# Smaller refills of a weight ring at its first and last turns, and bias products moved within PE's order

### What does this kernel compute?

```python
def clamped_swiglu(h):
    x_glu, x_lin = h[..., ::2], h[..., 1::2]
    x_glu = jnp.minimum(x_glu, SWIGLU_LIMIT)
    x_lin = jnp.clip(x_lin, -SWIGLU_LIMIT, SWIGLU_LIMIT)
    return x_glu * jax.nn.sigmoid(SWIGLU_ALPHA * x_glu) * (x_lin + 1.0)
...
    def expert_block(args):
        xb, e = args
        hb = clamped_swiglu(xb @ w1[e] + b1[e])
        return hb @ w2[e] + b2[e]
...
        x = x + merged @ w_out[layer]
        hn = rmsnorm(x, norm2_g[layer])
        x = x + moe(hn, router_w[layer], router_b[layer], expert_w1[layer], expert_b1[layer],
                    expert_w2[layer], expert_b2[layer])
```

### Which lines change?

The second quad of expert 1 is refilled as single, single, pair; the first quad of expert 2 as four singles; its second quad as two pairs. For that the first turn of SyncE's refill loop is written out. The w1 quads of the last three experts (except the last expert's second, which was loaded in smaller pieces before) are loaded as pairs, and each pair has a semaphore of its own on which PE waits. These semaphores are those of the weight units of the first stage, used on. PE's bias product of the second matrix moves ahead of the turn of the hidden values, and the bias product of the next expert's first matrix to between that turn and the second product. The same bytes are loaded and the same products computed.

```diff
--- before.py
+++ after.py
@@ -46,6 +46,7 @@
 PIECES = {**{c: W1_ROWS for c in range(0, 8, W1_ROWS)}, **{c: W2_ROWS // 2 for c in range(8, 12, W2_ROWS // 2)}}
 GROUP = 4
 TURNS = NE // GROUP
+PAIRED = [CHUNKS * e + k for e in (NE - 3, NE - 2, NE - 1) for k in (0, 4) if (e, k) != (NE - 1, 4)]
 NLIST = 32
 NWIN = T // SLOTS
 PI_IN = 3.1415925
@@ -301,7 +302,7 @@
         in_tab = sem("in_tab")
         in_name = {n: sem("in_" + n) for n in
                    ("g1", "feats", "rows", "fw1", "fw2", "fw3", "b3", "fvec", "decay", "dft", "dbc", "qkg", "b1", "rw", "rb", "g2b", "b2")}
-        in_unit = [sem(f"in_unit{i}") for i in range(8)]
+        in_unit = [sem(f"weights_in{i}") for i in range(8)]
         unit_hi, unit_lo = sem("unit_rounded"), [sem(f"unit_rest{i}") for i in range(2)]
         tile_hi, tile_lo = sem("first_tile_rounded"), sem("first_tile_rest")
         uhi_ready = sem("u_rounded")
@@ -367,6 +368,12 @@
         out_dve, out_act, out_stored = sem("out_ready_dve"), sem("out_ready_act"), sem("out_stored")
         first_ld = [sem(f"first_w1_chunks{k}_{k + 1}_loaded") for k in (0, 2)]
         tail_ld = {4: sem("last_w1_chunks4_5_loaded"), **{k: sem(f"last_chunk{k}_loaded") for k in range(6, 12)}}
+
+        unit_loads = [sum(1 + (name[:2] == "au") for n, (name, _) in enumerate(UNITS) if n % 8 == i) for i in range(8)]
+        parts_of_quads = ["early", "third", "third_pair"] + [(n, k) for n in PAIRED for k in (0, 2)]
+        signals_of = {p: 3 if p == "third" else 1 for p in parts_of_quads}
+        part_ld = {p: (in_unit[i % 8], 16 * (unit_loads[i % 8] + sum(signals_of[q] for q in parts_of_quads[i % 8:i + 1:8])))
+                   for i, p in enumerate(parts_of_quads)}
         bank_full, glu_half, lin_half = sem("last_bank_full"), sem("last_glu_half"), sem("last_lin_half")
         sig_half, mid_half, hact_half, y_other = sem("last_sig_half"), sem("last_mid_half"), sem("last_hact_half"), sem("last_y_other")
 
@@ -565,23 +572,41 @@
             sp.wait_ge(b2_ready, 1)
             place_bias(b2p, b2cut, b2_placed)
 
-            for k in (0, 2):
-                sp.wait_ge(chunk_used, k + 2)
-                load_w1(sp, 1, 4 + k, 2, k, loads_of(NSLOT)[0])
-            with sp.Fori(0, TURNS - 1) as it:
-                for n in range(NSLOT + 4, NSLOT + 4 + GROUP * CHUNKS):
-                    if not begins(n):
-                        continue
-                    used = n - NSLOT + PIECES[n % CHUNKS] - 1
-                    wait_used(it * GROUP + used // CHUNKS, it * (GROUP * 10) + 10 * (used // CHUNKS), used % CHUNKS)
-                    sp.dma_start(slot_dst(n % NSLOT, n % CHUNKS),
-                                 chunk_src(it * GROUP + n // CHUNKS, n % CHUNKS)).then_inc(loads_of(n % 48)[0], 16)
-            for n in range((TURNS - 1) * GROUP * CHUNKS + NSLOT + 4, NCH - 8):
-                if not begins(n):
-                    continue
-                e, part = divmod(n - NSLOT + PIECES[n % CHUNKS] - 1, CHUNKS)
-                wait_used(e, 10 * e, part)
-                sp.dma_start(slot_dst(n % NSLOT, n % CHUNKS), chunk_src(n // CHUNKS, n % CHUNKS)).then_inc(loads_of(n % 48)[0], 16)
+            for k, count, done in ((4, 1, part_ld["early"][0]), (5, 1, loads_of(NSLOT)[0]), (6, 2, loads_of(NSLOT)[0])):
+                sp.wait_ge(chunk_used, k - 4 + count)
+                load_w1(sp, 1, k, count, k - 4, done)
+
+            def refill(it, n):
+
+                used = n - NSLOT + PIECES[n % CHUNKS] - 1
+                wait_used(it * GROUP + used // CHUNKS, it * (GROUP * 10) + 10 * (used // CHUNKS), used % CHUNKS)
+                sp.dma_start(slot_dst(n % NSLOT, n % CHUNKS),
+                             chunk_src(it * GROUP + n // CHUNKS, n % CHUNKS)).then_inc(loads_of(n % 48)[0], 16)
+
+            def refill_in_parts(n, parts_of):
+
+                for k, count, done in parts_of:
+                    e, part = divmod(n + k + count - 1 - NSLOT, CHUNKS)
+                    wait_used(e, 10 * e, part)
+                    load_w1(sp, n // CHUNKS, n % CHUNKS + k, count, (n + k) % NSLOT, done)
+
+            PER_TURN = GROUP * CHUNKS
+            for n in range(NSLOT + 4, NSLOT + 4 + PER_TURN):
+                if n == 2 * CHUNKS:
+                    refill_in_parts(n, [(k, 1, part_ld["third"][0]) for k in range(3)] + [(3, 1, loads_of(n)[0])])
+                elif n == 2 * CHUNKS + 4:
+                    refill_in_parts(n, [(0, 2, part_ld["third_pair"][0]), (2, 2, loads_of(n)[0])])
+                elif begins(n):
+                    refill(0, n)
+            with sp.Fori(1, TURNS - 2) as it:
+                for n in range(NSLOT + 4, NSLOT + 4 + PER_TURN):
+                    if begins(n):
+                        refill(it, n)
+            for n in range((TURNS - 2) * PER_TURN + NSLOT + 4, NCH - 8):
+                if n in PAIRED:
+                    refill_in_parts(n, [(k, 2, part_ld[n, k][0]) for k in (0, 2)])
+                elif begins(n):
+                    refill(0, n)
             for k in (4, 6, 7, 8, 9, 10, 11):
                 n = NCH - CHUNKS + k
                 e, part = divmod(n - NSLOT + (k == 4), CHUNKS)
@@ -1014,13 +1039,16 @@
                     mm = pe.transpose(tbk[:, i * P:(i + 1) * P], hact[:, b, (i % 2)::2], ident)
                 mm.then_inc(t_full, 1)
 
-            def second(pos, odd, c0, nth, count, turned, last=False):
+            def bias_of_y(pos, odd, count):
 
                 pe.wait_ge(y_used, count)
                 for h in range(2):
                     wd = h ^ odd
                     pe.matmul(ybk[h * 64:(h + 1) * 64, :], selB[:, pos, :], b2p[:, wd * 512:(wd + 1) * 512],
                               start=True, stop=False, skip_group_check=True)
+
+            def second(odd, c0, nth, turned, last=False):
+
                 pe.wait_ge(t_free, turned)
                 for m in range(4):
                     if last and m == 1:
@@ -1110,26 +1138,42 @@
             pe.wait_ge(pad_rows, 2)
             pe.wait_ge(b2_placed, 192)
 
-            def wait_last_chunk(k):
-
-                if k == 0:
-                    pe.wait_ge(loads_of(CHUNKS * 3)[0], 16 * (TURNS - 1) * loads_of(CHUNKS * 3)[1] + 16 * loads_of(CHUNKS * 3)[2])
-                elif k in tail_ld:
-                    pe.wait_ge(tail_ld[k], 16)
+            def in_pairs(e):
+
+                def wait_chunk(k):
+                    n = CHUNKS * e + k // 4 * 4
+                    if n not in PAIRED:
+                        if k in tail_ld:
+                            pe.wait_ge(tail_ld[k], 16)
+                    elif k % 2 == 0:
+                        pe.wait_ge(*part_ld[n, k % 4])
+                return wait_chunk
+
+            def refilled_in_parts(wait_chunk, waits):
+
+                def wait_part(k):
+                    wait_chunk(k)
+                    if k in waits:
+                        pe.wait_ge(*waits[k])
+                return wait_part
 
             def counts(it, j):
 
                 return [it * (16 * loads_of(CHUNKS * j + k)[1]) + 16 * loads_of(CHUNKS * j + k)[2] for k in range(CHUNKS)]
 
-            def hidden_of_next(it, j, final=False):
+            def hidden_of_next(it, j, last=False):
 
                 j1 = (j + 1) % GROUP
                 e1 = it * GROUP + (j + 2)
-                wait_chunk = wait_last_chunk if final else chunks_of(CHUNKS * j1, counts(it + (j + 1) // GROUP, j1))
-                bias_of_hidden(j1 % 2, e1, e1, final)
-                products_of_hidden(CHUNKS * j1, wait_chunk, it * 10 + (6, 8, 10, 13)[j], xg[:, j1 // 2, :, (j1 % 2) * SLOTS:(j1 % 2 + 1) * SLOTS], final)
-
-            def finish_expert(it, j):
+                wait_chunk = in_pairs(e1 - 1) if last else chunks_of(CHUNKS * j1, counts(it + (j + 1) // GROUP, j1))
+                if not last and j == 0:
+                    wait_chunk = refilled_in_parts(wait_chunk, {4: part_ld["early"]})
+                if not last and j == 1:
+                    wait_chunk = refilled_in_parts(wait_chunk, {0: part_ld["third"], 4: part_ld["third_pair"]})
+                products_of_hidden(CHUNKS * j1, wait_chunk, it * 10 + (6, 8, 10, 13)[j], xg[:, j1 // 2, :, (j1 % 2) * SLOTS:(j1 % 2 + 1) * SLOTS],
+                                   last and j == 2)
+
+            def finish_expert(it, j, before_last=False):
 
                 use = it * 10 + (3, 6, 8, 10)[j]
                 if j == 0:
@@ -1150,8 +1194,10 @@
                     gather(0, 1, use + 1, it * 2 + 3)
                     use = use + 2
                 e1 = it * GROUP + (j + 1)
+                bias_of_y(j % 2, j % 2, e1)
                 turn_hidden(use, e1)
-                second(j % 2, j % 2, CHUNKS * j, counts(it, j), e1, use + 1)
+                bias_of_hidden((j + 1) % 2, e1 + 1, e1 + 1, before_last)
+                second(j % 2, CHUNKS * j, counts(it, j), use + 1)
 
             with pe.Fori(0, TURNS - 1) as it:
                 for j in range(GROUP):
@@ -1159,12 +1205,13 @@
```

(12 more changed lines are left out.)

### Where does the old version spend its time?

The page is one execution under the profiler, slowest core; times in us unless marked ns, Lnnn a source line. Parts: engine busy times, 40 slices in busy tenths (PEclk is TensorE's granted clock), DMA queues, the critical chain, the costliest instruction groups (busy, mean ns, idle before and its releaser), DMA issues.

```text
span 1172.2 us, 14021 instructions
## 1 busy us (share of the span) xinstructions
PE 1058.1 (90%) x5790; PEld 511.5 (44%) x5790; DVE 342.2 (29%) x674; ACT 197.4 (17%) x300; POOL 29.2 (2%) x26
## 2 busy tenths in 40 slices
PE   5989899999999999898889888998899889888987
PEld 4867879853333333333333333333333333333332
DVE  4689665641212121121112111221122112121211
ACT  4535543441010001000100010001000100000001
POOL 2300001020000000000000000000000000000000
PEclk9989999999999999999999999999999999999999
DMA  6433548878999999999999999999999999999995
GB/s 218 138 101 108 180 130 276 339 290 364 428 430 429 429 430 429 436 430 429 432 432 430 430 429 430 429 430 429 430 433 433 430 430 432 432 430 429 430 421 231
DMA packets 45194, 435.22 MB, mean 371 GB/s; under 512 B 4938, under 2 KB 23467, under 8 KB 27949
## 3 DMA queue, kind: packets, MB, share of 16 engines
q1 hardware_dynamic: 44400, 433.12, 88.8%
q10 hardware_dynamic: 766, 1.70, 0.5%
HBM read 433.17 MB, written 1.05 MB: 370 GB/s over the span
## 4 chain that ended last, share of the span: by engine, by line
PE 59%; DMA 30%; DVE 6%; ACT 3%; issue 1%; SPq 0%; DVEq 0%; ACTq 0%
DMA ring<-in_expert_w 30%; PE ps L987 24%; PE ps L1042 12%; PE ps L1064 5%; ACT shared L1431 2%; PE ps L658 1%; PE ps L659 1%; PE ps L660 1%; PE ps L964 1%; PE ps L1008 1%; DVE slot_parts L453 1%; PE ps L937 1%; PE ps L865 1%; PE ps L866 1%; PE ps L867 1%
## 5 line engine op out<-in xcount | busy, mean ns | idle before, releaser
L987 PE MATMUL ps<-ring,shared 128*64 128x512 f32 x2048 | 452.8, 597 | 32.7 <-DMA ring<-in_expert_w 32.3
L987 PEld LDWEIGHTS ps<-ring,shared 128*64 128x64 f32 x2048 | 148.6, 138 | 317.5 <-issue 263.8
L1042 PE MATMUL ps<-ring,shared 128*64 128x512 f32 x1024 | 227.0, 595 | 11.2 <-ACT shared L1431 11.0
L1441 ACT ACTIVATE shared<-shared 128x512 f32<-128x512 f32 x31 | 19.5, 630 | 707.2 <-DVE shared L1869 707.2
L1042 PEld LDWEIGHTS ps<-ring,shared 128*64 128x64 f32 x1024 | 71.1, 137 | 147.6 <-issue 131.8
L1869 DVE TENSOR_SCALAR shared<-ps 128x512 f32<-128x512 f32 x31 | 21.4, 692 | 388.4 <-PE ps L987 388.4
L1882 DVE COPY shared<-ps 64x512 f32<-64x512 f32 x31 | 21.2, 682 | 325.2 <-PE ps L1042 325.2
L658 PE MATMUL ps<-u_parts,slot_parts 128*128 128x256 f32 x224 | 66.3, 296 | 8.0 <-DVE slot_parts L1551 3.9
L453 DVE TENSOR_TENSOR slot_parts<-ring,slot_parts 128x2048 fp32r<-128x2048 f32 x24 | 55.4, 2309 | 33.1 <-ACT slot_parts L1214 33.1
L660 PE MATMUL ps<-u_parts,slot_parts 128*128 128x256 f32 x224 | 64.8, 289 | 0.0
L659 PE MATMUL ps<-slot_parts 128*128 128x256 f32 x224 | 64.8, 289 | 0.0
(11 more groups left out here) (278 smaller groups left out, 795.3 us busy)
## 6 DMA issues: line engine op xcount, KB each, us to landing
ring<-in_expert_w SPq DMA_DIRECT2D x61, 4096.0 KB, 28.3
ring<-in_expert_w SPq DMA_DIRECT2D x67, 2048.0 KB, 30.2
ring<-in_w_in SPq DMA_DIRECT2D x17, 1024.0 KB, 5.9
ring<-in_expert_w SPq DMA_DIRECT2D x6, 1024.0 KB, 31.2
ring<-in_w_out SPq DMA_DIRECT2D x4, 1024.0 KB, 9.6
ring<-in_w_hyena_up SPq DMA_DIRECT2D x2, 1024.0 KB, 6.3
ring<-in_w_attn_up SPq DMA_DIRECT2D x4, 512.0 KB, 11.5
xh<-in_x SPq DMA_DIRECT2D x2, 512.0 KB, 3.8
```

The source lines that it names most:

```text
L987: mm = pe.matmul(hid[h * 64:(h + 1) * 64, b, :], cols[:, k, :], w[:, c * 512:(c + 1) * 512], start=False, stop=(k == 7), skip_group_check= ...
L1042: mm = pe.matmul(ybk[h * 64:(h + 1) * 64, :], lhs, w[:, kk, wd * 512:(wd + 1) * 512], start=False, stop=(f == 7), skip_group_check=True)
```

### What were the times without the change?

| what | value |
|---|---|
| time, median of 3 | 1173.85 us |
| profiled execution: its time, its span | 1174.18 us, 1172.2 us |
| granted clock of TensorE, mean | 0.991 |
| PE busy | 1058.1 us (90%) |
| DVE, ACT busy | 342.2 us (29%), 197.4 us (17%) |
| first products of the experts (L987), PE | 452.8 us |
| second products (L1042), PE | 227.0 us |
| PE idle ahead of L987 for weights | 32.3 us in 17 waits, the longest 2.5 us |
| transfers: bytes, mean rate over the span | 435.22 MB, 371 GB/s |

### Faster or slower?

The changed kernel took 1168.53 us, the median of five runs (1167.42 to 1169.95); the kernel before took 1175.7 us beside it (1173.32 to 1176.23). The two medians are 7.2 us apart.

The account below looks back on a forecast made before the run. The prediction took transfers of expert weights to bound the kernel from about 285 us to 1150 us; 3.5 (start) + 3.5 (pairs at the end) + 0.5 (bias products) - 0.5 (rate) = 7 us, so 1166.8 us, range 1163.0 to 1170.5.

Parts of the forecast that it names:

- the refill as singles closes a hole of 5 us at about 274 us: Start of the experts: with expert 2's first quad as singles, the stream goes on at about 273 instead of 278: 5 us.
- 1.5 us are lost again, when expert 3's first quad waits for expert 1's second product: At about 302.3 us the stream needs slots free only at 303.06 less 0.43; some 1.5 us lost, leaving 3.5 us.
- pairs leave 3.55 us of products behind the last landing in place of 7.09, worth 3.5 us: Last experts: loaded as pairs, only 3.55 us of products remain after the last landing, not 7.09; 3.5 us gained.
- moved bias products save 0.5 us behind the last wait and only lengthen waits elsewhere: Last expert or two: 0.4 us saved, 0.5 us in sum; elsewhere they only lengthen PE's waits for transfers.
- smaller pieces cost about 0.5 us of rate: Pairs and singles, over some 20 chunks: 418 GB/s against 430, about 0.5 us lost.
- The way to the other side: Last experts' 24 chunks and dry spell: 400 GB/s or a disturbed stream costs 5 us, eats tail gain; about 1175 us.

### Why was the prediction right, and where its steps missed?

**The main cause.** The stream of expert weights (403 MB at 430 GB/s) sets the end, so the time that is won is what the stream no longer stands idle at its start, and what PE no longer lags behind its last landings. The first refills in singles and pairs alone gave 2.8 us (ratio 0.9976, 0.9967 to 0.9986), the pairs of the last three experts alone 2.6 us (0.9978, 0.9969 to 0.9987); added up 5.4 us of the 6.2 us measured (ratio 0.9947, 0.9935 to 0.9958), and the rest is within the intervals. That the start counts fully was shown by dose: with the refill of expert 2's first quad held back 14.0 us, the landing 800 us later came 13.95 us later and the kernel took 15.5 us longer. The moved bias products alone gave nothing (ratio 1.0, 0.9991 to 1.0009).

**The whole.** Forecast were 7 us less than 1173.85 us, 1166.8 us with a range of 1163.0 to 1170.5 us; measured were 1168.53 us and a gain of 6.2 us. The range held the time, which lay 1.7 us above the likeliest value. Part of that is the starting point: in the runs beside the changed kernel, the kernel before took 1175.7 us. Counted from the first gather of the experts to the end, the two profiles are 7.1 us apart: 4.1 us by the supply, 2.5 us by the pairs and 0.4 us by the bias products behind the last landing.

**Step: the refill as singles closes a hole of 5 us at about 274 us.** It held in place and nearly in size. In the first 35 us from the first gather of the experts the transfers moved 349 GB/s in place of 294, which is 1.93 MB or 4.5 us at 430 GB/s. After, the first 35 us and the next:

```profile
247.17:282.17 35.00, 33.78 (x190) 15.06 (x192) 12.22 (x30) 7.87 (x11) 4.27 (x2) 1.00 0.90 349
282.17:317.17 35.00, 33.67 (x178) 12.29 (x176) 6.30 (x17) 1.81 (x3) 0.00 (x0) 1.00 1.01 426
```

The kernel before, the same two stretches from its first gather:

```profile
245.32:280.32 35.00, 33.23 (x188) 15.01 (x190) 12.22 (x30) 7.86 (x11) 4.26 (x2) 1.00 0.75 294
280.32:315.32 35.00, 33.12 (x176) 12.26 (x174) 6.29 (x17) 1.80 (x3) 0.00 (x0) 1.00 1.01 433
```

**Step: 1.5 us are lost again, when expert 3's first quad waits for expert 1's second product.** This term was too large. In the second 35 us, in which that quad is issued, the transfers moved 426 GB/s in place of 433: 0.6 us were lost. No standstill came. In the trace after, the quad is issued at 304.5 us and lands 13.5 us later, where its 4.2 MB take 9.75 us at 430 GB/s; the pair ahead of it (issued at 293.0 us, 15.3 us to landing) lands only at 308.3 us. The stream still had work when the quad came. The forecast let twelve chunks be through at 302.3 us, which is about 304.1 us in this profile, where the experts begin 1.85 us later, because it counted 2.44 us for each from a start at 273 us. It left out the time from issue to landing (the first single took 5.6 us) and the lower rate of the first singles (328 GB/s from 275 to 280 us). Over both stretches the supply kept 3.7 us of headway, and 4.1 us at the landing at 1058.47 us, where 3.5 us were forecast. With the first refills alone, however, it was 2.9 us and, at the landing, 2.5 us, so the 3.5 us of the forecast lie between the two kernels.

The time from issue to landing fits the Trainium skill, "DMA: Bandwidth & Descriptors", section "Anatomy of one DMA — SWDGE (gpsimd) path", which gives a fixed cost of about 2.0 us on top of the bytes. This case's trace agrees, though its transfers are issued by SyncE: the quad that the kernel before issues at 277.6 us, into a stream that had moved nothing since 275 us, landed after 12.1 us, 2.35 us above the 9.75 us of its bytes.

**Step: pairs leave 3.55 us of products behind the last landing in place of 7.09, worth 3.5 us.** The mechanism was right, the size too large: 2.5 us with the pairs alone (109.0 us behind the landing near 1060 us, the last one before the last three experts, against 111.5). The whole change has 3.0 us here, but 0.4 us of them are the bias products: from that landing to the last one that the chain waits for it is 83.2 us in both kernels, and from there to the end 25.8 us with the pairs alone and 25.3 us in the whole change. What the forecast overlooked: once PE is nearer, the next landing becomes the limit. Ahead of the change, nothing behind 1119.12 us waited for weights; after it the chain waits until 1141.68 us for a pair of the last expert, which had been loaded as a pair before too. PE after, at those two places:

```profile
1117.22 3.65 PE L1012 MATMUL ps<-ring,shared 128*64 128x512 f32 x16 [0.59 <-DMA ring<-in_expert_w]
...
1141.73 7.09 PE L1012 MATMUL ps<-ring,shared 128*64 128x512 f32 x32 [0.67 <-DMA ring<-in_expert_w]
```

These two waits, 1.3 us, are what is left behind the landing near 1060 us. In the kernel before there is one, of 2.54 us:

```profile
1119.16 7.09 PE L987 MATMUL ps<-ring,shared 128*64 128x512 f32 x32 [2.54 <-DMA ring<-in_expert_w]
```

**Step: moved bias products save 0.5 us behind the last wait and only lengthen waits elsewhere.** The first half held, the second only in part: 0.42 us behind the last wait in the trace with them alone, and no difference in the time. Of the 13 us that PE's chain saved elsewhere, only 3.6 us became longer waits (35.9 us in place of 32.3); most of the rest went into the first products, which took 10.1 us more (462.9 us in place of 452.8) at a mean granted clock of 0.979 in place of 0.991, which the forecast did not have. A possible 1.0 to 1.4 us more of headway beside the mended start was not foreseen either, and only single traces speak for it.

**Step: smaller pieces cost about 0.5 us of rate.** No run shows this term. The three slices from about 1050 to 1140 us have 427, 427 and 425 GB/s; the kernel before has 429, 430 and 421 there, the same on average.

**The way to the other side**, that pairs and singles would run at 400 GB/s and eat the gain, did not come about: from 1145 to 1150 us the rate was 419 GB/s, and 418 before.

### What carries over to other kernels?

When a stream of transfers sets the end and its middle is full, look for the last moment at which it runs dry and for what PE still has to do behind its last landings: here a hole of 5 us at 275 us, in a kernel of 1175 us, was worth 2.8 us at the end by itself (1.6 to 3.9 us). Split a refill where the stream would stand idle until the last of its slots is free, and split the last loads where PE waits for a whole piece. Saving work on an engine that waits for the stream gives almost nothing by itself: 13 us less in PE's chain changed the time by less than 1.1 us.

### What did the runs show of the hardware that was not expected?

TensorE's clock was granted at half rate more often in the kernels with moved bias products, in which PE had less to do and waited longer. With the moved bias products alone, the mean granted clock was 0.979 to 0.985 in 11 runs, and 0.982 to 0.987 in five runs of the whole change, against 0.987 to 0.991 in 31 runs of the kernel before. In the traces the loss comes right behind some of the waits for weights of about 2 us and more: behind two of nine in the kernel before, and behind eight of 14 with the moved bias products alone. Six more groups of 32 products at 1.7 us more each are the 10.1 us by which its first products took longer. The kernel before, PE by line and the windows around one of them:

```profile
701.09 7.04 PE L987 MATMUL ps<-ring,shared 128*64 128x512 f32 x32
710.15 8.78 PE L987 MATMUL ps<-ring,shared 128*64 128x512 f32 x32 [2.02 <-DMA ring<-in_expert_w]
```

```profile
700.00:708.00 8.00, 8.00 (x40) 2.53 (x36) 3.62 (x13) 0.00 (x0) 0.00 (x0) 1.00 0.99 424
708.00:710.10 2.10, 0.13 (x2) 0.00 (x0) 0.00 (x0) 0.00 (x0) 0.00 (x0) 1.00 0.99 421
710.10:713.50 3.40, 3.35 (x12) 1.06 (x14) 0.00 (x0) 0.00 (x0) 0.00 (x0) 0.67 1.01 429
713.50:718.00 4.50, 4.50 (x22) 1.50 (x20) 0.00 (x0) 0.00 (x0) 0.00 (x0) 0.87 1.06 451
```

PE idled 2.02 us, the granted clock then fell from full (2.4 GHz) toward half (1.2 GHz), to a mean of 0.67 of full over the next 3.4 us, and the same 32 products took 8.78 us, 1.7 us more than elsewhere. In the middle that is paid out of the next wait. Not so at the start of the experts: in the profiles of the kernels with the pairs alone and with the bias products alone, the first gather took 5.44 us in place of 3.81, and the landing near 1060 us came 1.75 and 1.5 us later than before. That is how single profiles differ by more than the effect looked for, and why the sizes above are medians, or stretches compared only between profiles in which the first gather took 3.81 us, or behind the landing near 1060 us. In the Trainium skill, "TensorE: Matmul & The Clock Gate", section "What's actually happening", the throttled state is the default and activity releases it; these rows agree, as far as a fall behind an idle stretch and a rise under load show it. Not every such wait was followed by a fall: the one at 1119.16 us, of 2.54 us, was not.
